# The sampled tokens' attention as a pipeline over batches

## The chip, the cores and the metric

The kernel runs on one core of a Trainium2 chip. The metric is the device time of one execution in microseconds (us), from runs on the chip. The core's engines are TensorE (PE), VectorE (DVE), ScalarE (ACT), GpSimd (POOL) and SyncE (SP). Each works through its own list of instructions in order, and an instruction may wait for semaphores that other engines or landed transfers raise. SP computes nothing here: it issues transfers, as GpSimd does too.

## The reference

One inference step of a two-layer decoder in float32: 256 prompt tokens, and 8 batches of 8 sampled tokens each with 2048 past positions in a paged cache. Layer 0 is feed-forward, convolution, feed-forward; then shared keys and values are made, and layer 1 attends in three branches and has two more feed-forward halves. The part that matters is the sampled tokens' attention (16 heads of 64 over 4 key/value groups), cut from the reference:

```python
s_c = einsum('bgzqd,bngd->bgzqn', q, kc) * scale - slopes * dist_c     # 127 compressed blocks
p_c = masked_softmax(s_c, dist_c >= 0)
o_c = einsum('bgzqn,bngd->bgzqd', p_c, vc)
imp = einsum('bgqn,nj->bgqj', p_c.sum(axis=2), overlap)                # importance of 64-row blocks
score = where(forced, FORCE, where(causal, imp, NEG))
_, idx = lax.top_k(score, min(N_SELECT, n_sel))                        # 16 blocks a token and group
o_s = select_attend(q, qpos, idx, kb, vb, slopes)                      # softmax over the chosen blocks
o_w = window_dense(q, qpos, kw, vw, kpos, slopes)                      # softmax over the last 512 rows
o = gates[0] * o_c + gates[1] * o_s + gates[2] * o_w
return o @ w_o
```

Every score has its bias (slope by distance) added before the softmax. A block that isn't among the 16 chosen takes no part in `o_s`.

## The kernel before

The 128 rows of a batch's scores are 16 heads by 8 tokens. Its score matrix `S` lies in SBUF, 128 rows by 2816 columns in all: 2048 columns against the batch's past pages (`S_SEL`), the new tokens, 512 of the window, and 128 of compressed blocks (`S_CMP`). A block that isn't chosen is not skipped: a large negative number (the *drop*) is added to its 64 columns.

The batch loop holds five programs, one an engine, that meet by semaphores. PE, in `batch_scores` and `batch_values`: it turns (transposes) the batch's 16 key pages and then the window's keys, four tiles of 128 x 128 into one PSUM bank at a time (`turn_keys`, L943); ACT and DVE copy these to `KTb`. A *chunk* (L937) is two matmuls that multiply the queries `qbd` with 512 columns of turned keys. Chunk 0, the small scores, takes the new tokens and the compressed keys; chunks 1 to 4 the pages; chunk 5 the window. From the compressed probabilities come the importance sums (L968) and the importance (L974), from which DVE finds the 16 best by two rounds of `max` and makes the drop. DVE adds the bias to each chunk on its way from PSUM (L1878), adds the drop over the 2048 columns (L1907), takes the maximum (L1909, L1902), ACT exponentiates with the sum beside it (L1361), and DVE scales all columns by gate over sum (L1916, L1917). PE turns the probabilities in six groups (`turn_probs`, L922), ACT copies them to `PT`, and `batch_values` (L986) multiplies them with the values of new rows, compressed blocks, window and the 16 V pages, in one accumulation. The output is copied (L1366), turned (L1005) and copied to `oT` (L1928). Then the output projection starts, with its halves of high and low parts (ACT L1382, DVE L1542), after its weight slab has been split (ACT L1045, DVE L1406).

What sets the order is only the order in which each engine's program is written. PE turns the last batch's probabilities among the next batch's keys, so a little of the next batch runs beside the last one; but `S`, the queries and the statistics exist once. Key pages are fetched by SP, value pages by GpSimd, both by `load_pages` (L329 reads one page number, L331 issues the page); it waits for one semaphore for a whole batch of 16 pages. The window of a batch, 1 MB of keys and values, is issued by SP behind the batch's key pages (L464), into two slots.

Earlier in the program, the compression stage gathers cached rows by indirect transfers on GpSimd (L504), in a loop over halves of a batch, each with a copy of eight columns of row numbers to `cslot` (L499); ACT copies from them (L1131).

Of the kernel before, what the change touches and what calls it, by code (L numbers as in the profile page):

```python
# [57 lines left out]
S_SEL, S_NEW, S_WIN, S_WNEW, S_CMP = 0, PAST, PAST + TS, PAST + TS + WIN, PAST + 2 * TS + WIN  # L58
S_COLS = S_CMP + P
CREDIT = 2  # L60


def host_constants():
# [39 lines left out]
        ("sel_bias", sel_bias), ("cmp_bias_p", cmp_bias_p.reshape(P, -1)),  # L103
    ]
# [55 lines left out]
def program(nc, ins, outs, where):  # L160
    with ExitStack() as ctx:
# [43 lines left out]
        cslot = sb("cslot", P, CS, dt=I32)  # L205
# [23 lines left out]
        def slab_views(*shape):  # L229
# [40 lines left out]
        qbd = area(GF, 8192 + KT * T + 23 * P, 2, P)  # L270
        selb = area(HF, 0, PAST)
        KTb = area(SF, 0, 2, PAST)
        S = area(SF, 4096, S_COLS)
        KTw = area(SF, 4096 + S_COLS, 2, WIN)
        osb = tmp[:, 0, 0:P]
        ips = tmp[:, 1, 0:P]
        wst = [W[:, u, :].rearrange("p (r c) -> p r c", r=WR) for u in range(2)]
# [20 lines left out]
            conv_step ln_step hist_out cen_ready idx_ready slot_ready rt_turned rt_ready rl_ready vnew_ready  # L298
# [4 lines left out]
            s_scores s_biased c_max c_exp c_scaled imp_sum imp_sumout imp_ready s_max s_exp s_scaled pt_turned  # L303
            pt_out o_ready o_copied o_turned o_out qbd_ready selb_loaded ptrow_loaded y_turned y_out pool_step""".split()
# [4 lines left out]
        gathered = [sem("gathered0"), sem("gathered1")]  # L309
        half_used = [sem("half_used0"), sem("half_used1")]  # L310
        K_loaded, V_loaded, K_used, V_used = map(sem, ("K_loaded", "V_loaded", "K_used", "V_used"))
        V_last_loaded = sem("V_last_loaded")
        win_loaded = [sem("win_loaded0"), sem("win_loaded1")]
        win_used = [sem("win_used0"), sem("win_used1")]
# [1687 lines left out]
```

## Time and profile before

| | us |
|---|---|
| median of 3 runs (1906.7 to 1912.01) | 1906.74 |
| profiled execution | 1903.35 |
| its span | 1901.5 |
| mean granted clock, share of full | 0.934 |

| engine | busy us | share of the span |
|---|---|---|
| PE, matmuls | 1729.9 | 91% |
| DVE | 1178.8 | 62% |
| ACT | 720.4 | 38% |
| POOL | 217.7 | 11% |

The times come from runs without a profile, the rows below from one profiled execution whose own time is in the table. Busy time is that of instructions that compute or, on GpSimd, issue a transfer; a PE that is busy isn't necessarily at its full clock, and shares over the whole span are averages over stages with quite different limits. Most of the span is the matmuls of the feed-forward stages.

### The profile page before, as it was taken

The numbers are of one execution on the slowest core, as the hardware profiler recorded it, in microseconds if no ns is written. First come the engines' busy times: TensorE is split into PE (matmuls) and PEld (weight loads), VectorE is DVE, ScalarE is ACT, GpSimd is POOL, SyncE is SP. The second block draws the span as 40 slices with busy tenths as digits, with TensorE's granted clock in tenths as the row PEclk, the third lists the DMA queues.
The fourth block names the chain that finished last, engine by engine and source line by source line (L and its number), as shares of the span: only waits on it lengthen the run. The fifth ranks groups of instructions, "written<-read, shape, count | busy, mean of one in ns | idle before, by whom it ended". The sixth has DMA issues, their size and how long they took to land.

```text
span 1901.5 us, 35340 instructions
## 1 busy us (share of the span) xinstructions
PE 1729.9 (91%) x12409; PEld 1599.1 (84%) x12409; DVE 1178.8 (62%) x2082; ACT 720.4 (38%) x1090; POOL 217.7 (11%) x294
## 2 busy tenths in 40 slices
PE   6999999999999699999999999988857666999996
PEld 5999998788787699999999999976635545899995
DVE  6665565788886776655456655315566665766644
ACT  4332343555555443333233333235323424333321
POOL 0000021344453000000010000011003321000000
PEclk9999999899999899999999999957878888999998
DMA  5556575344445545545455545631035556455452
GB/s 145 155 152 170 146 203 148 105 116 124 120 126 209 172 124 142 153 137 155 128 159 148 154 129 156 128 97 41 7 117 191 180 176 183 125 155 144 130 152 66
DMA packets 368061, 264.72 MB, mean 139 GB/s; under 512 B 30880, under 2 KB 350867, under 8 KB 366689
## 3 DMA queue, kind: packets, MB, share of 16 engines
q1 hardware_dynamic: 350640, 202.77, 38.5%
q0 software_dynamic: 17344, 60.89, 10.2%
q8 instruction: 53, 0.87, 0.2%
q14 instruction: 24, 0.19, 0.0%
HBM read 259.95 MB, written 12.64 MB: 143 GB/s over the span
## 4 chain that ended last, share of the span: by engine, by line
PE 83%; DVE 8%; ACT 3%; issue 3%; SPq 1%; DMA 1%; DVEq 0%; POOL 0%; ACTq 0%
PE PSA L562 23%; PE PSA L564 22%; PE PSA L563 22%; PE PSA L673 3%; PE PSA L943 2%; PE PSA L937 2%; PE PSA L922 1%; PE PSA L870 1%; DVE small L1909 1%; PE PSA L813 1%; DVE S_f L1907 1%; DVE S_f32r L1406 1%; PE PSA L704 1%; PE PSA L703 1%; DVE S_f L1878 1%
## 5 line engine op out<-in xcount | busy, mean ns | idle before, releaser
L562 PE MATMUL PSA<-H_f32r,S_f32r 128*128 128x320 f32 (+1 forms) x1984 | 656.8, 331 | 25.3 <-DVE H_f32r L1542 24.3
L564 PE MATMUL PSA<-H_f32r,S_f32r 128*128 128x320 f32 (+1 forms) x1984 | 642.3, 324 | 0.0
L563 PE MATMUL PSA<-H_f32r,S_f32r 128*128 128x320 f32 x1728 | 539.9, 312 | 0.0
L1406 DVE TENSOR_TENSOR S_f32r<-W,S_f32r 128x2048 fp32r<-128x2048 f32 (+1 forms) x178 | 365.0, 2051 | 120.3 <-ACT S_f32r L1045 112.7
L562 PEld LDWEIGHTS PSA<-H_f32r,S_f32r 128*128 128x128 f32 x1984 | 379.3, 191 | 36.4 <-issue 23.5
L1045 ACT ACTIVATE S_f32r<-W 128x2048 fp32r<-128x2048 f32 (+1 forms) x178 | 305.2, 1714 | 272.7 <-PE PSA L564 260.3
L564 PEld LDWEIGHTS PSA<-H_f32r,S_f32r 128*128 128x128 f32 x1984 | 378.8, 191 | 11.9
L563 PEld LDWEIGHTS PSA<-H_f32r,S_f32r 128*128 128x128 f32 x1728 | 329.8, 191 | 0.5 <-issue 0.2
L563 PE MATMUL PSA<-G_f32r,S_f32r 128*128 128x320 f32 (+1 forms) x960 | 320.2, 334 | 0.0
L562 PE MATMUL PSA<-G_f32r,S_f32r 128*128 128x320 f32 x704 | 217.7, 309 | 1.2 <-DVE S_f32r L1406 1.2
L564 PE MATMUL PSA<-G_f32r,S_f32r 128*128 128x320 f32 x704 | 217.6, 309 | 0.0
L1078 ACT ACTIVATE tmp<-tmp 128x320 f32<-128x320 f32 x96 | 45.4, 472 | 443.5 <-DVE tmp L1476 443.5
L563 PEld LDWEIGHTS PSA<-G_f32r,S_f32r 128*128 128x128 f32 x960 | 182.0, 190 | 5.9
L1476 DVE TENSOR_TENSOR tmp<-PSA,stat 128x320 f32<-128x320 f32 x96 | 47.2, 491 | 181.9 <-PE PSA L564 181.0
L1649 DVE SCALAR_TENSOR_TENSOR H_f<-G_f,wdw,H_f 128x256 f32<-128x256 f32 x480 | 152.3, 378 | 0.0
L504 POOL DMA_INDIRECT G_f<-in_cache_kv,cslot x128 | 128.2, 1002 | 48.9 <-issue 35.8
L562 PEld LDWEIGHTS PSA<-G_f32r,S_f32r 128*128 128x128 f32 x704 | 132.2, 188 | 1.4 <-issue 1.4
L564 PEld LDWEIGHTS PSA<-G_f32r,S_f32r 128*128 128x128 f32 x704 | 132.2, 188 | 0.0
L331 POOL DMA_DIRECT2D G_f<-in_cache_kv x112 | 62.4, 557 | 504.8 <-issue 504.8
L1137 ACT ACTIVATE H_f32r<-PSA 128x512 fp32r<-128x512 f32 x128 | 76.7, 599 | 114.0 <-PE PSA L673 113.4
L1639 DVE TENSOR_TENSOR G_f32r<-PSA,H_f32r 128x512 fp32r<-128x512 f32 x128 | 88.3, 690 | 47.4 <-ACT H_f32r L1137 47.4
L673 PEld LDWEIGHTS PSA<-const,W 128*128 128x128 f32 (+1 forms) x576 | 73.9, 153 | 25.8 <-issue 4.7
(259 smaller groups left out, 1890.7 us busy)
## 6 DMA issues: line engine op xcount, KB each, us to landing
W<-in_w_ff_in SPq DMA_DIRECT2D x176, 512.0 KB, 5.0
W<-in_w_ff_out SPq DMA_DIRECT2D x64, 704.0 KB, 4.5
G_f<-in_cache_kv SPq DMA_DIRECT2D x144, 128.0 KB, 2.4
G_f<-in_cache_kv POOLq DMA_DIRECT2D x112, 128.0 KB, 3.0
W<-in_w_pw SPq DMA_DIRECT2D x16, 512.0 KB, 5.1
W<-in_state_kv_win SPq DMA_DIRECT2D x8, 1024.0 KB, 6.7
out_win_sample<-in_state_kv_win POOLq DMA_DIRECT2D x1, 8064.0 KB, 9.7
W<-in_w_kv SPq DMA_DIRECT2D x6, 1024.0 KB, 5.0
```

What stands on the lines that cost most here:

```text
L331: eng.dma_start(page[:, k, :], src).then_inc(loaded, 16)
L504: pool.indirect_dma_start(out=STG[u][:, s, :], out_offset=None, in_=pairs, in_offset=bass.IndirectOffsetOnAxis(ap=cslot[:, 8 * u + s:8 * u ...
L562: pe.matmul(out, w[0], x[0], start=start, stop=False)
L563: pe.matmul(out, w[0], x[1], start=False, stop=False)
L564: return pe.matmul(out, w[1], x[0], start=False, stop=stop)
L673: tr = pe.transpose(PS[5 + c][:, g * n:g * n + n], RL[0:n, c, g * P:g * P + P], ident[0:n, 0:n])
L1045: act.activation(flat_slab[u][HI][:, 0:ph.cols], flat_slab[u][RAW][:, 0:ph.cols], ACT.Copy) \
L1137: act.activation(self.RT[:, j % 2, c, 0:4 * n], PS[5 + c][:, 0:4 * n], ACT.Copy) \
L1406: dve.tensor_tensor(lo, raw, hi, ALU.subtract).then_inc(m["lo_ready"], 1)
L1476: dve.tensor_tensor(tmp[:, u, :], PS[2 * u + gate][:, 0:T], stat[:, 2, :], ALU.mult) \
L1639: dve.tensor_tensor(RTs[1][:, j % 2, c, 0:4 * P], PS[5 + c][:, 0:4 * P], RTs[0][:, j % 2, c, 0:4 * P], ALU.subtract).then_inc(m["rt_ready" ...
L1649: dve.scalar_tensor_tensor(o, x(b * TAPS_AT_ONCE + (a + 1)), wdw[:, bass.ds(b * (TAPS_AT_ONCE * KT) + (a * KT + KT + k), 1)], o, ALU.mult, ...
```

## The change

It touches two stages.

In the compression stage GpSimd's loop with its copies of row numbers is written out: pairs of gathers, each waiting for ACT's and DVE's reading of the buffer from a batch before.

In the sampled tokens' attention all five programs are written out over the 8 batches and reordered. `S`, the queries and the statistics exist twice. PE's list interleaves three batches: chunks and probabilities of batch b, turned keys, small scores and importance of batch b+1, values and the turned output of batch b-1. The numbering of chunks is shifted: the small scores have a function of their own, chunks 0 to 3 are the pages, chunk 4 the window. The drop isn't added by DVE any more: it is turned by PE (`turn_drop`), and two further matmuls in each of chunks 0 to 3 multiply 32 of its rows with a 0/1 table of the columns of each block (`block_keys`), accumulating in the same bank. Bias and running extremum are one DVE pass (`minus_biased`, a negated sum with its minimum), and the exponential gets a scale of -1. The probabilities aren't scaled: the three branches' outputs lie side by side in PSUM, and `combine` multiplies them by their factors and adds them.

Pages are fetched by fours (`load_quad`, one load of four page numbers without a check of bounds, a semaphore for each four). The windows are fetched by GpSimd into three slots (one is a buffer of another stage).

```diff
-        def load_pages(eng, b, c, page, used, count, loaded):
-
-            eng.wait_ge(used, count)
-            eng.sem_inc(m["passed"], 1)
-            for k in range(NPAGE):
-                n = eng.value_load(ptrow[0:1, bass.ds(b * NPAGE + k, 1)], min_val=0, max_val=NPOOL - 1)
+        def load_quad(eng, b, i, c, page, loaded):
+
+            _, numbers = nc.values_load_multi_w_load_instructions(
+                ptrow[0:1, b * NPAGE + QUAD * i:b * NPAGE + QUAD * i + QUAD], engines=[eng.engine], min_val=0,
+                max_val=NPOOL - 1, skip_runtime_bounds_check_because="a page table holds numbers of pages of the pool")
+            for k, n in enumerate(numbers, QUAD * i):
                 src = cache[bass.ds(n, 1), :, c, :, :].rearrange("a t g d -> t (a g d)")
-                eng.dma_start(page[:, k, :], src).then_inc(loaded, 16)
-
+                eng.dma_start(page[:, k, :], src).then_inc(loaded[i], 16)
...
-            def load_keys(i, off):
-
-                b, u = i * 2 + off, off % 2
-                load_pages(sp, b, 2, kpg, K_used, b + 1, K_loaded)
-                sp.wait_ge(win_used[u], i + (off // 2 + 1))
-                sp.sem_inc(m["passed"], 1)
-                sp.dma_start(W[:, u, :], ins["state_kv_win"].rearrange("b (p r) c g d -> b p (r c g d)", r=WR)
-                             [bass.ds(b, 1)].rearrange("a p c -> p (a c)")).then_inc(win_loaded[u], 16)
...
-            load_pages(sp, NB - 1, 3, kpg, K_used, NB + 1, V_last_loaded)
+            for i in range(QUADS):
+                load_quad(sp, 0, i, 2, kpg, K_loaded)
+            sp.wait_ge(m["pc_added"], 1)
+            sp.dma_start(block_keys, ins["const"][:, const.shape[1] + PAST + 512:]).then_inc(m["blocks_loaded"], 16)
+            for b in range(1, NB):
+                for i in range(QUADS):
+                    sp.wait_ge(K_used, QUADS * (b - 1) + i + 1)
+                    load_quad(sp, b, i, 2, kpg, K_loaded)
...
-            with pool.Fori(0, NB) as b:
-                for u in range(2):
-                    pool.wait_ge(half_used[u], b + 1)
...
+            for b in range(NB):
+                for j in range(CS // 2):
+                    if b:
+                        pool.wait_ge(m["rl_ready"], (b - 1) * 16 + 2 * j + 2)
+                    for s in range(2 * j, 2 * j + 2):
...
-            load_pages(pool, 0, 3, vpg, V_used, 1, V_loaded)
+            pool.wait_ge(m["lo_ready"], PH["q"].end + CREDIT)
+
+            def load_window(b):
+                src = ins["state_kv_win"].rearrange("b (p r) c g d -> b p (r c g d)", r=WR)[b]
+                pool.dma_start(W_slots[wslot[b]], src).then_inc(win_loaded[wslot[b]], 16)
+
+            load_window(0)
+            load_window(2)
+            for i in range(QUADS):
+                load_quad(pool, 0, i, 3, vpg, V_loaded)
...
-            with pool.Fori(1, NB - 1) as b:
-                load_pages(pool, b, 3, vpg, V_used, b + 1, V_loaded)
+            pool.wait_ge(m["oP_turned"], 4)
+            pool.wait_ge(m["stored"], 16 * (4 + NB))
+            pool.wait_ge(m["kv_stored"], 16)
+            load_window(1)
+            for b in range(1, NB):
+                if b > 2:
+                    pool.wait_ge(win_used, b - 2)
+                    load_window(b)
+                for i in range(QUADS):
+                    if b < NB - 1:
+                        pool.wait_ge(V_used, QUADS * (b - 1) + i + 1)
+                        load_quad(pool, b, i, 3, vpg, V_loaded)
...
+                i, q = r // 2, r % 2
+                if r == 2 * QUADS:
+                    pe.wait_ge(win_loaded[wslot[b]], 16 * wturn[b])
+                elif q == 0:
+                    pe.wait_ge(K_loaded[i], 16 * QUAD * (b + 1))
+                if r > 1:
+                    keys_out(b, r - 2)
+                elif b:
+                    keys_out(b - 1, r + TURNS - 2)
+                for c in range(QUAD):
+                    src = kpg[:, QUAD * i + c, q * P:q * P + P] if i < QUADS else wst[b][:, c, q * P:q * P + P]
+                    mm = pe.transpose(PS[q][:, c * P:c * P + P], src, ident)
+                    if r and q == 0 and c == 0:
+                        mm.then_inc(K_used, 1)
+                mm.then_inc(m["kt_turned"], 1)
+
...
+            def turn_drop(b):
+                pe.wait_ge(m["drop_ready"], b + 1)
+                pe.transpose(PS[4][:, 0:P], dropx, ident).then_inc(m["drop_turned"], 1)
+
...
+            def chunk(b, c):
+
+                n, u = CHUNKS * b + c, b % 2
+                if n > 1:
+                    pe.wait_ge(m["s_biased"], n - 1)
+                keys_out(b, 2 * c)
+                keys_out(b, 2 * c + 1)
+                bank = PS[2 + n % 2]
+                for q in range(2):
+                    half = slice(q * HD, q * HD + HD)
+                    keys = KTb[:, q, 512 * c:512 * c + 512] if c < QUADS else KTw[:, q, :]
+                    mm = pe.matmul(bank[half, :], qbd[:, u, q, half], keys, start=True, stop=c == QUADS)
+                if c < QUADS:
+                    pe.wait_ge(m["drop_out"], b + 1)
+                    blocks = slice(32 * c, 32 * c + 32)
+                    for q in range(2):
+                        half = slice(q * HD, q * HD + HD)
+                        mm = pe.matmul(bank[half, :], dropT[blocks, half], block_keys[blocks, :], start=False, stop=True)
+                mm.then_inc(m["s_scores"], 1)
...
+            def values(b):
...
+                pe.wait_ge(m["pt_out"], GROUPS * (b + 1))
+                if b:
+                    pe.wait_ge(m["o_out"], 2 * b)
...
                 for k in range(NPAGE):
-                    mm = value(7 + k, P, page[:, k, :], last=k == NPAGE - 1)
+                    if k % QUAD == 0:
+                        pe.wait_ge(loaded[k // QUAD], 16 * QUAD * turn)
+                    mm = value(AT_SEL, k, P, page[:, k, :], last=k == NPAGE - 1)
+                    if k > QUAD and k % QUAD == 1:
+                        mm.then_inc(V_used, 1)
                 mm.then_inc(m["o_ready"], 1)
...
+            def turn_out(b):
+                pe.wait_ge(m["o_combined"], b + 1)
+                pe.matmul(PS[7][0:HD, 256:384], osb, ident, start=True, stop=True).then_inc(V_used, 1)
+                pe.matmul(PS[7][HD:P, 256:384], osb, ident, start=True, stop=True).then_inc(m["o_turned"], 1)
+
+            small_scores(0)
+            turn_quad(0, 0)
+            turn_quad(0, 1)
+            importance_sum(0)
+            turn_quad(0, 2)
+            importance(0)
+            turn_quad(0, 3)
+            pe.wait_ge(m["blocks_loaded"], 16)
+            turn_drop(0)
+            turn_quad(0, 4)
+            for b in range(NB):
+                more = b + 1 < NB
+                chunk(b, 0)
+                chunk(b, 1)
+                if more:
+                    small_scores(b + 1)
+                    turn_quad(b + 1, 0)
+                chunk(b, 2)
+                if more:
+                    turn_quad(b + 1, 1)
+                chunk(b, 3)
+                if more:
+                    importance_sum(b + 1)
+                chunk(b, 4)
+                if more:
+                    importance(b + 1)
+                if b:
+                    values(b - 1)
+                if more:
+                    turn_quad(b + 1, 2)
+                turn_probs(b, 0)
+                turn_probs(b, 1)
+                if b:
+                    turn_out(b - 1)
+                if more:
+                    turn_quad(b + 1, 3)
+                turn_probs(b, 2)
+                turn_probs(b, 3)
+                if more:
+                    turn_drop(b + 1)
+                    turn_quad(b + 1, 4)
+                turn_probs(b, 4)
+                turn_probs(b, 5)
+            values(NB - 1)
+            turn_out(NB - 1)
...
+            def exps(x, bias, total):
+                return act.activation(x, x, ACT.Exp, bias=bias, scale=-1.0, accum_out=total)
...
+            def exps_sel(b):
+                u = b % 2
+                act.wait_ge(m["s_biased"], CHUNKS * b + QUADS)
+                exps(S_all[0][u], small[:, 2 + u, 4:5], small[:, u, 5:6]).then_inc(m["s_exp"], 1)
...
+            for b in range(NB):
+                more = b + 1 < NB
+                if more:
+                    keys(b + 1, 0)
+                    keys(b + 1, 1)
+                    exps_cmp(b + 1)
+                    keys(b + 1, 2)
+                    keys(b + 1, 3)
+                    importance_sum(b + 1)
+                exps_sel(b)
+                exps_win(b)
+                if more:
+                    keys(b + 1, 4)
+                for g in range(4):
+                    probs_out(b, g)
...
+            def minus_biased(out, scores, bias, first, low_):
+
+                return dve.tensor_tensor_reduce(out, scores, bias, -1.0, first, ALU.add, ALU.min, low_)
...
+            def combine(b):
+                u = b % 2
                 settle()
-                dve.tensor_scalar(S[:, S_WIN:S_CMP], S[:, S_WIN:S_CMP], small[:, 0, 13:14], None, ALU.mult)
-                dve.tensor_scalar(S[:, 0:S_WIN], S[:, 0:S_WIN], small[:, 0, 12:13], None, ALU.mult) \
-                    .then_inc(m["s_scaled"], 1)
-                assert steps[1] - sbase == SSTEPS
...
+                dve.wait_ge(m["o_ready"], b + 1)
+                did(dve.tensor_tensor(oparts, PS[7][:, 0:3 * HD].rearrange("p (r d) -> p r d", r=3),
+                                      small[:, u, 12:15].rearrange("p (r a) -> p r a", a=1).broadcast_to([P, 3, HD]),
+                                      ALU.mult))
+                settle()
+                dve.tensor_reduce(osb, oparts.rearrange("p r d -> p d r"), AX_X, ALU.add).then_inc(m["o_combined"], 1)
-
...
-                sblk = S[:, 0:PAST].rearrange("p (j l) -> p j l", l=SB)
-                drop = imp[:, 3, 0:NSEL - 1].rearrange("p (j a) -> p j a", a=1).broadcast_to([P, NSEL - 1, SB])
-                did(dve.tensor_tensor(sblk, sblk, drop, ALU.add))
...
-                dve.tensor_reduce(small[:, 0, 1:2], S[:, 0:S_WIN], AX_X, ALU.max, negate=True) \
-                    .then_inc(m["s_max"], 1)
```

Place one is GpSimd's list, where window b now stands. Before, SP issues the window (L464) behind the last key page of the batch (`in_cache_kv`, L331); `win_used0` is raised by the values of an earlier batch that read the slot, and the next batch's pages follow (`K_used`). SP, before:

```order
L331 ISA
L331 DMA G_f<-in_cache_kv 128x256
L464 DMA W<-in_state_kv_win 128x2048 [waits win_used0]
L468 UNCONDITIONAL_BRANCH
L468 ISA
L329 ISA [waits K_used]
L329 TENSOR_LOAD ptrow
L329 ISA x2
L331 ISA
L331 DMA G_f<-in_cache_kv 128x256
```

GpSimd after, the end of batch 2's value pages, window 3 and the first pages of batch 3; `V_used` is raised by PE in the values of the batch before and in the turn of its output:

```order
L340 TENSOR_LOAD ptrow [waits V_used]
L345 ISA
L345 DMA G_f<-in_cache_kv 128x256
L345 ISA
L345 DMA G_f<-in_cache_kv 128x256
L345 ISA
L345 DMA G_f<-in_cache_kv 128x256
L345 ISA
L345 DMA G_f<-in_cache_kv 128x256
L541 DMA rows<-in_state_kv_win 128x2048 [waits win_used]
L340 TENSOR_LOAD ptrow [waits V_used]
L345 ISA
```

The window moved from SP's list, behind key pages, to GpSimd's, behind the value pages of the batch before and their waits.

Place two is PE's list around the turned window keys, which wait for the window (`win_loaded0`). Before, they follow the turned key pages of the same batch, and the importance and the chunks follow (`kt_out` are the copies of turned keys, `s_biased` those of scores). PE, before:

```order
L943 MATMUL PSA<-const,W 128x128 [waits kt_out0,win_loaded0]
L943 MATMUL PSA<-const,W 128x128 x3
L943 MATMUL PSA<-const,W 128x128 [waits kt_out1]
L943 MATMUL PSA<-const,W 128x128 x3
L968 MATMUL PSA<-const,S_f 128x128 [waits c_scaled]
L937 MATMUL PSA<-S_f,G_f 64x512 [waits s_biased,kt_out1,kt_out0]
L937 MATMUL PSA<-S_f,G_f 64x512
L974 MATMUL PSA<-const,tmp 128x33 [waits imp_sumout]
```

PE after, the same place (L967 turns keys, L988 the drop, L1024 probabilities, L1001 are scores, L1007 the drop's matmuls):

```order
L1024 MATMUL PSA<-const,S_f 128x128 x3
L988 MATMUL PSA<-const,G_f 128x128 [waits drop_ready]
L967 MATMUL PSA<-const,W 128x128 [waits kt_out1,win_loaded0]
L967 MATMUL PSA<-const,W 128x128 x3
L967 MATMUL PSA<-const,W 128x128 [waits kt_out1]
L967 MATMUL PSA<-const,W 128x128 x3
L1024 MATMUL PSA<-const,S_f 128x128 [waits pt_out,s_exp]
L1024 MATMUL PSA<-const,S_f 128x128 x3
L1024 MATMUL PSA<-const,S_f 64x128 [waits pt_out,s_exp]
L1001 MATMUL PSA<-S_f,G_f 64x512 [waits kt_out0,s_biased]
L1001 MATMUL PSA<-S_f,G_f 64x512
L1007 MATMUL PSA<-H_f,G_f 64x512 [waits drop_out]
```

The next batch's window keys now stand ahead of this batch's last two groups of probabilities; the next batch's chunks follow, each with two matmuls for the drop. The values and the first turned key pages of the order above stand earlier in the same iteration.

## Rows read from the trace of the kernel before

**Rows 1.** The page's first line: the whole execution.

```profile
span 1901.5 us, 35340 instructions
```

**Rows 2.** The gathers' line (L504), who waited for it: us, times.

```profile
  ACT W L1131: 0.5, 1
```

**Rows 3.** Timeline, first small scores and tail: start, us, engine, line, operation, tiles, idle before.

```profile
1365.85 0.69 PE L937 MATMUL PSA<-kT,G_f 128*64 128x64 f32 x8 [2.40 <-DVE G_f L1833]
...
1600.90 1.91 ACT L1045 ACTIVATE S_f32r<-W 128x2048 fp32r<-128x2048 f32 x1 [1.55 <-DMA W<-in_w_o]
1602.84 2.29 DVE L1406 TENSOR_TENSOR S_f32r<-W,S_f32r 128x2048 fp32r<-128x2048 f32 x1 [6.74 <-ACT S_f32r L1045]
...
1606.01 2.99 ACT L1382 ACTIVATE H_f32r<-H_f 128x320 fp32r<-128x320 f32 x8 [1.54 <-DVE H_f L1928]
```

**Rows 4.** Windows: one batch, and the start of the next.

```profile
core 0: us, PE busy (x) PEld busy (x) DVE busy (x) ACT busy (x) POOL busy (x), PEclk, DMA share, GB/s
1450.70:1480.10 29.40, 20.02 (x284) 14.25 (x284) 18.30 (x43) 10.05 (x20) 8.98 (x17) 0.85 0.56 179
1480.20:1484.10 3.90, 3.86 (x25) 3.09 (x26) 2.10 (x11) 1.19 (x4) 1.61 (x4) 0.50 0.68 197
```

**Rows 5.** Chain of waits in that batch: start, us, engine, tile, line.

```profile
1470.74 2.29 DVE S_f L1907
...
1473.06 2.36 DVE small L1909
```

**Rows 6.** Lines by form, all eight batches: busy us, mean ns, idle before.

```profile
L1878 DVE TENSOR_TENSOR S_f<-PSA,H_f 128x512 f32<-128x512 f32 x32 | 21.3, 686 | 12.9 <-PE PSA L937 12.9
...
L1361 ACT ACTIVATE S_f<-S_f,small 128x2112 f32<-128x2112 f32 x8 | 16.4, 2055 | 29.7 <-DVE small L1909 29.7
```

**Rows 7.** Timeline of PE in that batch.

```profile
1450.78 1.68 PE L922 MATMUL PSA<-const,S_f 128*64 128x128 f32 x7 [2.04 <-DVE S_f L1917]
1452.39 0.70 PE L937 MATMUL PSA<-kT,G_f 128*64 128x64 f32 x8
1452.87 0.64 PE L937 MATMUL PSA<-kcT,G_f 128*64 128x128 f32 x4
...
1454.35 1.91 PE L943 MATMUL PSA<-const,G_f 128*128 128x128 f32 x8
...
1456.91 1.04 PE L943 MATMUL PSA<-const,G_f 128*128 128x128 f32 x8
...
1458.25 1.14 PE L943 MATMUL PSA<-const,G_f 128*128 128x128 f32 x8
1459.22 0.60 PE L922 MATMUL PSA<-const,S_f 128*128 128x128 f32 x4
...
1462.10 0.39 PE L968 MATMUL PSA<-const,S_f 128*128 128x128 f32 x2
...
1464.44 1.94 PE L937 MATMUL PSA<-S_f,G_f 128*64 128x512 f32 x8
...
1471.05 0.43 PE L986 MATMUL PSA<-rowsS,G_f 64*32 64x64 f32 x16 [1.75 <-DMA G_f<-in_cache_kv]
...
1471.99 1.97 PE L986 MATMUL PSA<-G_f 128*32 128x64 f32 x128
```

**Rows 8.** Timeline of GpSimd, a value page in that batch.

```profile
1453.56 0.54 POOL L331 DMA_DIRECT2D G_f<-in_cache_kv  x1 [0.69 <-issue]
```

**Rows 9.** Lines of page issues (L329, L331) and L517: ns min/median/max, first and last.

```profile
L329 POOLq FUSED_REGOPS  x208: 46/152/173, 1267.0 to 1585.9; - x104
...
L329 POOLq TENSOR_LOAD <-ptrow x112: 284/295/488, 1266.1 to 1585.6; - x112
...
L331 POOL DMA_DIRECT2D G_f<-in_cache_kv x112: 536/536/998, 1268.0 to 1586.7; - x112
...
L517 POOL DMA_DIRECT2D out_conv_sample<-rows x8: 497/513/534, 586.1 to 589.6; - x8
```

**Rows 10.** The window's transfers (L464).

```profile
DMA to landing us min/median/max: 4.9/6.7/7.6
```

More of the change, by code:

```diff
@@ L980, in batch_values, with small_scores @@
-            def batch_values(i, off, page=vpg, loaded=None):
-                b, u = i * 2 + off, off % 2
-                def value(c, n, v, first=False, last=False):
+            def small_scores(b):
+                u = b % 2
+                pe.wait_ge(m["qbd_ready"], b + 1)
+                if b:
+                    pe.wait_ge(m["drop_out"], b)
+                for at, n, keys in ((0, TS, lambda q: kT[:, 0, q, SEQ:]), (TS, TS, lambda q: kT[:, 1, q, SEQ:]),
+                                    (2 * TS, P, lambda q: kcT[:, b, q, :])):
+                    for q in range(2):
+                        half = slice(q * HD, q * HD + HD)
+                        mm = pe.matmul(PS[4][half, at:at + n], qbd[:, u, q, half], keys(q), start=True, stop=True)
+                mm.then_inc(m["sm_scores"], 1)
@@ new lines, in act_program @@
+            keys(0, 0)
+            keys(0, 1)
+            exps_cmp(0)
+            keys(0, 2)
+            keys(0, 3)
+            importance_sum(0)
+            keys(0, 4)
+            drop_out(0)
+            for b in range(NB):
[13 more added lines that the diff above has]
+                    probs_out(b, g)
+                if more:
+                    drop_out(b + 1)
+                for g in range(4, GROUPS):
+                    probs_out(b, g)
@@ new lines, in chunk @@
+            def chunk(b, c):
+                n, u = CHUNKS * b + c, b % 2
+                at = small[:, 2 + u, c + (c == QUADS):]
+                if c and c < QUADS:
+                    dve.wait_ge(m["s_biased"], n)
+                else:
+                    dve.wait_ge(m["sm_biased"], b + 1)
+                dve.wait_ge(m["s_scores"], n + 1)
+                out, bias = (Ssel[:, TS + 512 * c:TS + 512 * c + 512], selb[:, 512 * c:512 * c + 512]) if c < QUADS else \
+                    (Swin[:, TS:TS + WIN], cn("win_bias"))
+                minus_biased(out, PS[2 + n % 2][:, :], bias, at[:, 0:1], at[:, 1:2]).then_inc(m["s_biased"], 1)
@@ new lines, in out @@
+            def out(b):
+                dve.wait_ge(m["o_turned"], b + 1)
+                for g in range(2):
+                    half = slice(g * HD, g * HD + HD)
+                    src = PS[7][half, 256:384].rearrange("p (q g z r) -> p g q z r", q=2, g=2, z=NZ)[:, g, :, :, :]
+                    dst = oT[half, :, SEQ + b * NQ:SEQ + b * NQ + NQ].rearrange("p (q z) r -> p q z r", q=2)
+                    dve.tensor_copy(dst, src).then_inc(m["o_out"], 1)
+            queries_of(0)
+            small_biased(0)
@@ new lines, in dve_program @@
+            scaled_cmp(0)
+            keys(0, 5)
+            select(0)
+            for r in range(6, TURNS):
+                keys(0, r)
+            queries_of(1)
+            for b in range(NB):
+                more = b + 1 < NB
+                chunk(b, 0)
+                chunk(b, 1)
+                if more:
+                    small_biased(b + 1)
+                chunk(b, 2)
+                if more:
+                    scaled_cmp(b + 1)
+                chunk(b, 3)
+                chunk(b, 4)
+                if more:
+                    select(b + 1)
+                if b:
+                    combine(b - 1)
+                if more:
+                    keys(b + 1, 5)
+                weights(b)
+                if b:
+                    out(b - 1)
+                if b + 2 < NB:
+                    queries_of(b + 2)
+                if more:
+                    for r in range(6, TURNS):
+                        keys(b + 1, r)
@@ L1937, in dve_program @@
             low(0, PH["o"].base + 1, PH["o"].cols)
-            batch_out(NB - 1)
-            steps[0], steps[1] = 0, sbase + NB * SSTEPS
+            combine(NB - 1)
+            out(NB - 1)
             for k in range(KT):
```

396 lines of the change are left out of this document (152 added, 244 removed).

## The prediction

> **What bounds the kernel now.** I read the span and the totals first, then the windows by batch, the chain of waits and the timeline of one batch, last the lines that issue transfers. The profiled execution took 1903.35 us, its span 1901.5 [rows 1]; the median of the runs stands 3.4 above it. Of the two places that the change touches, the compression stage hides its gathers: in all of it one wait of ScalarE, 0.5 us, was for them [rows 2]. The other is the sampled tokens' attention, from the first scores against the prompt's keys at 1365.85 to the first half of o rows at 1606.01: 240.1 us [rows 3]. Eight batches and some 10 us of first turns and last output make that up: about 28.7 a batch (the one shown, a longer one, 29.4): PE is busy 20.0 of them, VectorE 18.3, ScalarE 10.1, GpSimd 9.0, the DMA engines 0.56 [rows 4]. No engine is full, since a batch is serial: in the chain the drop (2.29) and the maximum over 2112 columns (2.36) stand alone [rows 5], then the exponential of 2.06 follows, which waits for that maximum [rows 6], then the scaling of the probabilities, for which PE idled 2.04 us before the first turn [rows 7]. After such idling PE has the 1.2 GHz level: eight turns take 1.91 us at 1454.35 and 1.04 at 1456.91 [rows 7], and 3.9 us on end had a granted clock of 0.50 [rows 4].
>
> **What a batch costs after.** PE's order is now one interleaved list, so I add PE by rows at full clock [rows 7]. A chunk's scores are four of the records that take 1.94 for eight: 0.97, some 0.9 in a row with others. The drop by matmul puts the same again on chunks 0 to 3: 1.8 each, +3.6 us of PE in a batch. Chunks 8.1, five quads of turned keys at 1.04 = 5.2, six groups of turned probabilities at 0.60 = 3.6, importance twice 0.39, small scores 0.6 (0.70 and 0.64 at half clock), values from 1471.05 to 1473.96 = 2.9, the output's turn 0.4: 21.6. Each row ends with a tail of about 0.17 that the next overlaps (1458.25 and 1.14 pass 1459.22 by so much), some 18 times: 18.5. VectorE loses the drop, both maxima, the scaling and the scaled gates, and gains a combine of about 0.9; some 12.5 us. ScalarE keeps about 11. With 1.5 us for waits a batch in which nothing else is late takes 20.
>
> The pass that adds bias and finds the maximum has no row. It is bounded by the addition alone, 0.69 for 512 columns, and twice that, 1.4 [rows 6]; I take 1.0. Either lies beside the 1.8 us of a chunk on PE, so it costs nothing; uncovered it would show only after chunk 4, below 1 us a batch. K pages go by quads on SP, which has a whole batch for 16 of them and moves no window any more: nothing. The compression stage's unrolled gathers: nothing, or the 0.5 of rows 2 back; the cover is the work of PE and ScalarE between two pairs.
>
> **The new wait.** GpSimd issues window b behind all four V quads of batch b-1, in order. Each V quad waits until values(b-2) have read the old pages, and values(b-2) stand on PE in iteration b-1. The same iteration's fifth quad, on PE, waits for window b. Queued behind that quad on PE are probabilities 4 and 5 and all of the next batch. Windows 0 to 2 are fetched early, so windows 3 to 7, five iterations, run through this ring. I call A the way from values' sixth page (it releases the first V quad) to the window's landing, B the way from there to the next sixth page.
>
> A: GpSimd's page took 1.23 us (0.54 and 0.69 before it) [rows 8]. Out of the 1.23 go the single TENSOR_LOAD 0.295, and and FUSED_REGOPS 0.152 and 0.046 [rows 9]: 0.74 left, an upper end. The lower end is the transfer instruction itself, 0.536; transfers without register work followed at 0.513 [rows 9]. I take 0.60, since part of the register work ran beside the instruction before: 16 x 0.60 = 9.6. A TENSOR_LOAD of four numbers has no row: between 0.295, one latency, and four times that, 1.18; I take the middle, 0.7, four times: 2.8. The window's instruction 0.54 like a page's, its landing 4.9 to 7.6, median 6.7 with K and V pages beside it [rows 10]; now only the last V pages are beside it, so 5.5. With 0.1 for the release, A = 18.5 (15.3 with every low end, 24.8 with every high one).
>
> The Trainium skill, "Runtime: NRT & Kernel Launch", section "Instruction fetch mechanics", gives about 200 ns per register for such loads, even in bulk, so 0.8 for four; the trace has 295 ns for one, and no row for four. By it A would be 18.9 and the sum 2 us higher. Its "DMA: Bandwidth & Descriptors", section "Anatomy of one DMA — SWDGE (gpsimd) path", makes a transfer 2.0 us plus its bytes over 436 GB/s, an estimate of 4.4 for the 1 MB window, under the least of rows 10; by that alone the sum would be 5.5 us lower.
>
> B: the fifth quad 1.9 and probabilities 4 and 5 in 1.7, both at the 1.2 GHz level [rows 7], since PE has idled: it reaches that quad 6 us after the sixth page and waits 12.5. Then chunk 0, partly at that level, 2.6; chunk 1 1.8; small scores 0.6; quad 1.0; chunk 2 1.8; quad 1.0; chunk 3 1.8; importance 0.4; chunk 4 0.9; importance 0.4; values to the sixth page 1.6: 17.5 with every tail counted, 16.7 taken (16 to 18). A + B = 35.2 a batch, against 28.7 now. So the wait that goes (VectorE's serial passes) is replaced by a longer one.
>
> **The sum** from the first small scores: the first batch's turns, five quads at half clock 9.5, small scores 1.1, importance 0.8: 11.5 with rounding. Batch 0, without values but partly at half clock, 18. Batch 1, 20. Batch 2 to the sixth page, B without the 3.6 and 0.8 of half clock: 12.3. Then A, 18.5, and four times 35.2 = 140.8. After the last window 3.6; batch 7, which turns no keys but waits for its exponential, 16. The tail: ScalarE's split of the first output slab 1.9 and VectorE's low part 2.3 [rows 3] now stand between the probabilities and the last combine, which with turn, copies and hops takes 2.2: 6.4. Together 247.1, 7.0 more than 240.1: 1910.35 for the profiled execution, and with the 3.4 above it **1913.7**.
>
> **Rivals.**
> 1. The window isn't late (faster). All batches take about 21: 11.5 + 18 + 6 x 21 + 16 + 6.4 = 177.9, 62 less: 1844. For it: the long VectorE passes do go. Against it: A would have to be 6 us, and 16 transfer instructions alone are 8.6 [rows 9]. 8%.
> 2. The ring is short: pages at 0.54, the four-number load at 0.3, a landing of 4.9: A + B = 31 to 32. Five times some 4 us: about 1892. It hangs on the low ends all holding together. 9%.
> 3. On the other side, slower: the half clock lasts longer than I count. With it through chunk 1 and the quad behind, chunk 0 costs 1.0 more, chunk 1 1.8, small scores 0.6, the quad 0.9: 4.3 a batch, five times: 1935. For it: PE idles 12.5 us each time, longer than any wait in rows 7. It decides as soon as half clock outlasts chunk 0; in rows 7 it held from 1450.78 to some 1456.9, in rows 4 for 3.9 us. 10%.
> 4. The page's pace isn't set by the register work and stays 1.23: 19.7 instead of 12.4, +7.3 a batch, five times: 1950. 4%.
> 5. The change doesn't do what it says: batches don't overlap, since PE, in order, is held by the window. That is the main case, 69%; with A and B as bounded it reaches from 1898 to 1931, and every end at once would pass that.
>
> **How the numbers follow.** What can be told from no change is 0.3%, 5.7 us, here 1901.0 to 1912.5; the main case's 1913.7 lies just above, and 0.24 us in A + B moves it back in. Of its 69 I put 8 below, 25 within, 36 above. Faster: 8 + 9 + 8 = 25%. Same: 25%. Slower: 36 + 10 + 4 = 50%. The range 1891 to 1937 leaves out rivals 1 and 4, half of 2 and the ends of the main case, 2 in 10 together.
>
> **What would show it.** In the changed profile: the window's transfer on GpSimd right behind the sixteenth V page, the fifth quad's first turn waiting about 12 us for it in five iterations, 35 us apart; the pages 0.6 apart; a chunk with its drop 1.8; the clock at 0.5 for some 5 us after each wait; batches 0 and 1 near 20. A fifth quad without idle time before it, in iterations 2 to 6, proves me wrong, as does a batch bounded by VectorE's new pass, and as do waits for gathers in the compression stage.

## The result, and the profile after

The changed kernel takes 1933.07 us in the median of 4 runs (1927.03 to 1935.98), the kernel before 1907.25 in the same comparison: a ratio of 1.0112 on record, with a 95% interval from 1.0085 to 1.0140 (the quotient of the two medians alone is 1.0135). It is slower, by more than the 0.3% that can be told from no change. The forecast was 1913.7, in a range from 1891 to 1937.

Its profiled execution took 1927.03, 23.7 more than that of before. Nearly all of it lies in one stretch, from the first small scores to the first half of o rows: 1365.27 to 1628.90, 263.6 us, against 240.2 [rows 3]. The sums over that stretch, of the windows view (columns as in [rows 4]), first of the kernel before, then of the one after:

```profile
1365.85:1606.01 240.16, 162.71 (x2272) 114.45 (x2272) 148.62 (x333) 81.84 (x161) 53.72 (x96) 0.85 0.52 162
```

```profile
span 1925.4 us, 34247 instructions
...
1365.27:1628.90 263.63, 189.35 (x2432) 110.56 (x2432) 94.35 (x341) 80.11 (x162) 54.12 (x101) 0.86 0.46 144
```

VectorE lost 54 us of work, as the change promises, and PE gained 27. PE was idle about as long before (77.5 us) as after (74.3), so by these sums alone PE's added work could be the whole loss. The batches show where the idle time now lies; the same view batch by batch:

```profile
1375.70:1394.70 19.00, 18.28 (x119) 9.64 (x118) 11.59 (x45) 8.70 (x18) 0.00 (x0) 1.00 0.40 123
1394.70:1416.70 22.00, 21.81 (x307) 12.65 (x308) 11.63 (x44) 9.72 (x21) 5.24 (x10) 1.00 0.44 125
1416.70:1453.70 37.00, 23.54 (x307) 14.08 (x306) 11.68 (x44) 9.99 (x21) 12.45 (x24) 0.85 0.62 200
1453.70:1490.40 36.70, 24.84 (x307) 14.35 (x308) 11.66 (x43) 9.81 (x21) 9.11 (x17) 0.83 0.44 144
```

Batches 0 and 1 take 19 and 22 us at full clock, faster than the 28.7 of before; from batch 2 on each takes about 37. Some 22 of them are the work that batch 1 shows (21.8 busy); most of the rest is a wait. Who waits, for what, us in total, how often, the longest (the waits of PE from 1400 to 1610):

```profile
PE PSA L967 <- DMA W<-in_state_kv_win: 39.6, 3, 13.9
PE PSA L967 <- DMA rows<-in_state_kv_win: 27.2, 2, 15.8
```

Five waits for a window, 66.8 us together. GpSimd's timeline shows what the window stood behind:

```profile
1432.20 2.32 POOL L345 DMA_DIRECT2D G_f<-in_cache_kv  x4 [11.45 <-PE PSA L1032]
1434.93 2.32 POOL L345 DMA_DIRECT2D G_f<-in_cache_kv  x4 [0.42 <-issue]
1437.67 2.32 POOL L345 DMA_DIRECT2D G_f<-in_cache_kv  x4 [0.42 <-issue]
1440.69 2.32 POOL L345 DMA_DIRECT2D G_f<-in_cache_kv  x4 [0.71 <-issue]
1443.00 0.53 POOL L541 DMA_DIRECT2D W<-in_state_kv_win  x1
1470.43 2.32 POOL L345 DMA_DIRECT2D G_f<-in_cache_kv  x4 [26.89 <-PE PSA L1032]
```

PE's values (L1032) release the first four pages, sixteen pages go out in 10.8 us, and the window follows them. A page takes 0.58 us, a group of four 2.73 with the load of its page numbers. The chain of waits goes through the same places and shows PE on the other side:

```profile
1442.47 0.53 POOL G_f L345
1443.00 7.21 DMA W<-in_state_kv_win
1450.25 1.97 PE PSA L967 x8
1452.22 1.49 PE PSA L1024 x7
1453.71 1.91 PE PSA L1001 x4
1455.62 1.32 PE PSA L1007 x4
1456.94 1.01 PE PSA L1001 x4
1457.95 1.00 PE PSA L1007 x4
```

After the window the turned keys take 1.97 where they take 1.02 elsewhere, and the first chunk 3.2 where it takes 2.0: PE is at its lower level of 1.2 GHz. The windows view gives a granted clock of 0.50 for the first 3.46 us after the wait:

```profile
1450.25:1453.71 3.46, 3.46 (x17) 3.05 (x18) 1.38 (x2) 0.60 (x1) 0.00 (x0) 0.50 0.33 100
```

The trace of before couldn't show three durations, which these lines give (minimum, median, maximum): the load of four page numbers and the pass of bias and minimum with its read of the result, both in ns, and the landing of all eight windows, in us:

```profile
L340 POOLq TENSOR_LOAD <-ptrow x28: 315/321/534, 1266.3 to 1590.3; - x28
...
L1932 DVE DVE_READ_ACCUMULATOR2_ANT small<- x64: 81/83/85, 1366.6 to 1615.1; 128x1 f32 x64
L1932 DVE CUSTOM_DVE_ANT_0 S_f<-PSA,H_f,small x32: 750/751/752, 1378.0 to 1613.4; 128x512 f32<-128x512 f32 x32
...
DMA to landing us min/median/max: 5.2/7.1/10.8
```

The compression stage shows neither gain nor loss: no instruction waits for its gathers any more, the first small scores come 0.6 us earlier, and the time outside the stretch (median less stretch) is 1669.4 us after and 1667.1 before, within 0.3% of the kernel's time.

### The profile page after: what moved, and what is told of

Same layout as the page of the kernel before. It is cut to its first block, busy times and chain, and to the rows that moved or that the text cites. A ratio compares the mean times of both kernels' runs of the same rounds, so it can differ in the third digit from the quotient of the medians.

```text
span 1925.4 us, 34247 instructions
## 1 busy us (share of the span) xinstructions
PE 1755.7 (91%) x12569; PEld 1594.1 (83%) x12569; DVE 1125.2 (58%) x2092; ACT 718.6 (37%) x1090; POOL 225.2 (12%) x285
## 4 chain that ended last, share of the span: by engine, by line
PE 85%; DVE 5%; issue 3%; ACT 3%; DMA 2%; SPq 1%; POOL 0%; POOLq 0%; DVEq 0%; ACTq 0%
PE PSA L583 22%; PE PSA L585 22%; PE PSA L584 22%; PE PSA L694 3%; PE PSA L1001 2%; PE PSA L967 2%; PE PSA L1007 2%; PE PSA L891 1%; DMA W<-in_state_kv_win 1%; DVE S_f32r L1501 1%; PE PSA L1032 1%; PE PSA L834 1%; PE PSA L1024 1%; ACT S_f32r L1130 1%; PE PSA L725 1%
## 5 line engine op out<-in xcount | busy, mean ns | idle before, releaser
L507 POOL DMA_INDIRECT G_f<-in_cache_kv,cidx x128 | 139.0, 1086 | 432.5 <-DVE cidx L1686 266.6
L694 PE MATMUL PSA<-const,W 128*128 128x128 f32 (+1 forms) x576 | 89.4, 279 | 6.3 <-ACT W L1216 3.7
```

The lines of the kernel that those rows point to most:

```text
L507: pool.indirect_dma_start(out=STG[s // 8][:, s % 8, :], out_offset=None, in_=pairs, in_offset=bass.IndirectOffsetOnAxis(ap=cidx[:, b * CS ...
L694: tr = pe.transpose(PS[5 + c][:, g * n:g * n + n], RL[0:n, c, g * P:g * P + P], ident[0:n, 0:n])
```

## The experiments

All keep the whole computation. The theory is that the waits form a ring: window b stands behind GpSimd's value pages of batch b-1, these wait for the values of batch b-2, and PE runs those behind its wait for window b-1. A round then takes as long as the way once around. The chief rival is that PE's added work, the drop's matmuls, makes the kernel slower by itself, and the wait only covers it. Times are medians; the stretch is that of the profiled execution, as above; the ratio is to the kernel before.

| kernel | us (lowest to highest) | ratio, interval | stretch |
|---|---|---|---|
| changed | 1933.07 (1927.03 to 1935.98) | 1.0112, 1.0085 to 1.0140 | 263.6 |
| window a batch ahead (1) | 1864.43 (1858.88 to 1865.07) | 0.9743, 0.9687 to 0.9800 | 192.5 |
| window half way (2) | 1911.09 (1903.64 to 1915.98) | 0.9997, 0.9969 to 1.0024 | 240.4 |
| window on SP (3) | 1862.43 (1857.42 to 1863.55) | 0.9735, 0.9678 to 0.9791 | 191.3 |
| drop on VectorE (4) | 1905.34 (1897.18 to 1909.92) | 0.9960, 0.9929 to 0.9990 | 232.5 |
| 1 and 4 (5) | 1843.00 (1840.97 to 1848.81) | 0.9647, 0.9611 to 0.9682 | 172.6 |
| PE kept busy (6) | 1927.44 (1921.38 to 1938.88) | 1.0108, 1.0054 to 1.0163 | 259.9 |
| 1, two passes (7) | 1863.43 (1858.15 to 1866.78) | 0.9748, 0.9710 to 0.9786 | 193.2 |
| 5, drop later (8) | 1837.95 (1831.99 to 1844.93) | 0.9635, 0.9592 to 0.9678 | 167.7 |
| 8, window on SP (9) | 1840.65 (1836.95 to 1841.53) | 0.9639, 0.9607 to 0.9671 | 166.9 |

The stretch is the sharper measure. It began at 1365.3 in the changed kernel's profile and between 1365.7 and 1377.5 in the others, though the code ahead of it is the same in all of them.

**1. The window a batch ahead.** Only GpSimd's order changes:

```diff
-                if b > 2:
-                    pool.wait_ge(win_used, b - 2)
-                    load_window(b)
+                if 2 < b + 1 < NB:
+                    pool.wait_ge(win_used, b - 1)
+                    load_window(b + 1)
```

> The changed kernel, with one move in GpSimd's list: each window from the third on is issued one batch earlier, behind the value pages of batch b-2 instead of b-1. Theory (ring): the five waits for a window in iterations 2 to 6 go, batches 2 to 6 fall from some 37 us to the 22.0 of batch 1, and PE has no half clock there: the changed profile's stretch of 263.6 us becomes 10.5 + 18.9 + 6 x 22 + 17 + 6 = 184, the time about 1850 (1840 to 1865). Rival A (PE's added work, the drop's matmuls above all, makes it slower and the window only covers it): the time stays above 1900. Rival B (a window on GpSimd's queue is slow wherever it stands, since value pages are moved at the same time): some waits stay, 1870 to 1900.

It took 1864.43, at the upper edge of what was expected; the stretch is 8 us longer than the 184 of the forecast and began 7.6 later than the changed kernel's. Against that kernel the stretch fell by 71 us: PE's idle time by 61.3 (the 66.8 of waits go, 5.5 of others come), its busy time by 9.8. The whole stretch and two batches of it in the windows view:

```profile
1372.84:1565.37 192.53, 179.51 (x2432) 103.46 (x2432) 93.96 (x341) 79.37 (x161) 54.31 (x101) 0.98 0.63 198
...
1447.19:1469.71 22.52, 22.08 (x307) 12.75 (x308) 11.59 (x44) 9.70 (x21) 8.43 (x16) 1.00 0.72 231
1469.71:1491.67 21.96, 21.77 (x306) 12.61 (x308) 11.55 (x44) 9.69 (x21) 8.23 (x16) 1.00 0.72 243
```

In these two PE is busy all but 0.2 to 0.4 us and at full clock; no wait for a window is left. The chief rival falls: with every matmul of the drop still there, the kernel is faster than the one before, by 2.6%.

**2. The window half way.** It is issued behind two of the four fours of pages:

```diff
-                if b > 2:
-                    pool.wait_ge(win_used, b - 2)
-                    load_window(b)
                 for i in range(QUADS):
+                    if i == 2 and 2 < b + 1 < NB:
+                        pool.wait_ge(win_used, b - 1)
+                        load_window(b + 1)
                     if b < NB - 1:
```

> The changed kernel, with the window issued between the second and the third four of the value pages of batch b-1, instead of behind all four. Ring: each of five waits is shorter by two fours of pages, 2.73 us each in the changed profile, so 5.5 x 5 = 27 less: about 1904 (1898 to 1912). Rival (the window lands late because the transfers are, not because it is issued late): within 10 us of the changed kernel.

1911.09, 22 less; the stretch is 23.3 shorter, 4.7 for each of five waits, where two fours of pages are 5.5. PE's five waits for a window are 43.7 together, 23.1 less than the 66.8:

```profile
PE PSA L967 <- DMA W<-in_state_kv_win: 26.1, 3, 9.4
PE PSA L967 <- DMA rows<-in_state_kv_win: 17.6, 2, 9.1
```

The wait follows the place in the list, nearly in proportion, as the ring has it.

**3. The window on SP.** GpSimd issues only value pages; SP issues window b behind the key pages of batch b:

```diff
                     load_quad(sp, b, i, 2, kpg, K_loaded)
+                if b > 2:
+                    sp.wait_ge(win_used, b - 2)
+                    src = ins["state_kv_win"].rearrange("b (p r) c g d -> b p (r c g d)", r=WR)[b]
+                    sp.dma_start(W_slots[wslot[b]], src).then_inc(win_sp[wslot[b]], 16)
...
```

> The changed kernel, with windows 3 to 7 issued by SP behind the key pages of their own batch, a whole batch ahead of their use, in the other kind of queue. Ring: the same as the window moved ahead on GpSimd, about 1850, within 6 us of it. Rival B (the queue matters, not the place in the order): clearly faster than the window moved ahead on GpSimd, by 15 us or more.

1862.43, 2 us from experiment 1, with overlapping intervals. It is the place in the order, not the queue.

**4. The drop on VectorE**, in the changed kernel's order of windows. The bias plus the drop is written to the score buffer ahead of the scores; PE's turn of the drop, its copy and two matmuls in each of four chunks go:

```diff
...
-                    for q in range(2):
-                        half = slice(q * HD, q * HD + HD)
-                        mm = pe.matmul(bank[half, :], dropT[blocks, half], block_keys[blocks, :], start=False, stop=True)
...
+            def fill(b, c):
...
+                did(dve.tensor_tensor(out, bias, drop, ALU.add))
...
```

> The changed kernel with its order of windows, but the drop added by VectorE to the bias ahead of the scores (four passes of 512 columns a batch into the score buffer), instead of two matmuls in each of four chunks; the drop's turn and copy go too. Ring with the drop's matmuls inside it: a batch is 4 x 1.0 us and a turn shorter wherever it stands, 8 x 4.2 = 34 less: about 1899 (1892 to 1906). Rival A (PE's added work is the whole loss of 24 us): 1903 or less too, but then the window moved ahead should bring nothing. Rival C (the wait for the window swallows it, as that is set by transfers alone): only batches 0, 1 and 7 gain, 12 us: 1920.

1905.34, 28 less; the stretch is 31.1 shorter. From one batch's small scores to the next it is 15.9 instead of 18.9, 19.4 instead of 22.0, and in the ring 31.5 to 33.9 instead of 35.5 to 38.2: the drop's matmuls are a part of the ring, and without them it is shorter by their length, about 4 us. PE's five waits for a window are as long as before the edit, 67.0 together:

```profile
PE PSA L967 <- DMA W<-in_state_kv_win: 40.8, 3, 13.7
PE PSA L967 <- DMA rows<-in_state_kv_win: 26.2, 2, 14.2
```

So both causes are real, and neither alone makes the kernel slower than the one before: with the drop's matmuls and no late window the ratio is 0.9743, with the late window and no such matmuls 0.9960. The window's place is worth 71 us of the stretch, the drop's matmuls 31.

**5. Both together.**

> The window issued a batch ahead and the drop added to the bias by VectorE, both together. With the ring gone PE sets the pace (22.1 of 22.5 us busy at full clock in the kernel with the window ahead), so the drop's 4 x 1.0 us and its turn come off every batch: 18.3 a batch, 8 x 4.2 = 34 less than the 1864 of the window ahead: about 1831 (1825 to 1842). Rival A (transfers take over: 5 MB a batch, DMA engines 0.72 busy at 22.5 us, would be 0.88 at 18.3, and value pages come late): a batch stays near 21, about 1852. Rival B (VectorE's four more passes stand between scores and exponential): 1842 to 1850.

1843.00, 1 us above the main forecast's range and inside rival B's: the stretch is 20 shorter than experiment 1's, not 34, so the two gains add up to 91 of 102 us. A batch takes 19.8, with PE busy for 17.6 of it. The waits of PE from 1400 to 1530:

```profile
PE PSA L967 <- DVE S_f L1989: 10.2, 7, 1.7
PE PSA L1028 <- issue: 3.2, 4, 1.7
```

Turned keys wait for a copy of keys (L1989) that stands in VectorE's list behind the new passes. That is rival B's kind of wait, at another place than it named.

**8. The same, with the passes put later**, two behind the last copies of keys and two beside the chunks (the edit against experiment 5):

```diff
+                if b:
+                    fill(b, 2)
                 chunk(b, 2)
...
+                if b:
+                    fill(b, 3)
                 chunk(b, 3)
...
-                    for r in range(6, TURNS, 2):
-                        if r < TURNS - 2:
-                            fill(b + 1, 0)
-                            fill(b + 1, 1)
-                        else:
-                            fill(b + 1, 2)
-                            fill(b + 1, 3)
+                    for r in range(6, TURNS):
                         keys(b + 1, r)
-                        keys(b + 1, r + 1)
+                    fill(b + 1, 0)
+                    fill(b + 1, 1)
```

> The window ahead and the drop on VectorE, with the drop's four passes put in other places of VectorE's list: two behind the copies of the last turned keys, two beside the chunks that need them. In the profile of the first version PE waited 10.2 us, 7 times, for a copy of turned keys that stood behind such passes. If that wait is what was missing of the expected 34 us: a batch 18.6 instead of 19.8, 1843 becomes 1834 (1829 to 1838). If late value pages set the pace there (the DMA engines 0.80 to 0.84 busy), the time stays within 4 us of 1843.

1837.95. Against experiment 5 the times overlap and don't tell them apart; the stretch is 4.9 shorter. The waits of the same 130 us:

```profile
PE PSA L1028 <- DMA G_f<-in_cache_kv: 6.9, 2, 5.0
PE PSA L1028 <- issue: 3.3, 3, 1.7
...
PE PSA L967 <- DVE S_f L1989: 1.5, 5, 0.3
```

The wait for the copies is nearly gone (10.2 to 1.5), and batches 2 to 4 are 18.0 to 18.6 apart, where experiment 5 has 19.4 to 19.9. The two waits for value pages (6.9) aren't new: they stand at 1521 and 1527, in the last iteration, and experiment 5 has two of 5.8 together at 1533 and 1538, behind the 130 us shown. Over the whole stretch the waits for copies fell by 8.7 us (11.6 to 2.9), and PE's idle time by 5.6; other waits took back the rest. This is the lowest median here, 3.65% under the kernel before; experiment 9 can't be told from it.

**9. And the window on SP.**

> The same, with windows 3 to 7 on SP's queue behind the key pages of their batch, so that GpSimd issues value pages alone. If GpSimd's list of pages and windows makes the value pages late: another 0.5 to 1 us a batch, 4 to 8 less than the kernel with the windows on GpSimd. If the transfers share the DMA engines anyway and the issue doesn't matter: within 4 us of it.

1840.65: no difference that the times could tell, and a stretch 0.8 shorter. GpSimd's issue isn't what makes the value pages late there. The DMA engines' load rose from 0.52 over the stretch of the kernel before to 0.72 over that of experiment 8, and around the two waits in the last iteration, where SP issues the output weights beside the last pages, the windows view has it at 1.05, no less than full:

```profile
1513.00:1527.00 14.00, 6.26 (x174) 3.16 (x176) 4.76 (x12) 2.91 (x4) 3.27 (x7) 0.83 1.05 248
```

Whether this load makes the pages late wasn't tried by itself.

**6. PE kept busy through the wait:**

```diff
                     turn_drop(b + 1)
+                    if b > 1:
+                        pe.wait_ge(m["s_biased"], CHUNKS * (b + 1) - 1)
+                        for _ in range(88):
+                            pe.transpose(PS[2 + CHUNKS * (b + 1) % 2][:, 0:P], ident, ident)
                     turn_quad(b + 1, 4)
```

> The changed kernel, with 88 turns of the identity on PE (some 11 us of work, into a score bank that the next chunk overwrites) between the drop's turn and the wait for the window, in iterations 2 to 6: PE doesn't idle there. If the 1.2 GHz level after the wait is part of the loss: the fifth quad 1.0 instead of 1.97, two groups of probabilities 0.76 instead of 1.49, chunk 0 with its drop 2.0 instead of some 2.9: 2.6 a batch, 13 less, about 1920 (1914 to 1926). If the level brings nothing or the added turns outlast the wait: 1933 or more.

1927.44, above the range that was expected, and its own range covers that of the changed kernel: the times don't tell. The timeline of PE says that the added turns ended before the window came, so PE idled 1.7 to 6.0 us all the same (88 turns took 9.8 us, the waits 13.4 on the mean). The turned keys after four of the five waits:

```profile
1450.59 1.97 PE L967 MATMUL PSA<-const,W 128*128 128x128 f32 x8 [3.01 <-DMA W<-in_state_kv_win]
...
1487.41 1.09 PE L967 MATMUL PSA<-const,rows 128*128 128x128 f32 x8 [1.73 <-DMA rows<-in_state_kv_win]
...
1560.93 1.09 PE L967 MATMUL PSA<-const,W 128*128 128x128 f32 x8 [3.60 <-DMA W<-in_state_kv_win]
...
1598.22 1.97 PE L967 MATMUL PSA<-const,rows 128*128 128x128 f32 x8 [5.98 <-DMA rows<-in_state_kv_win]
```

After two of the five waits the turned keys ran at full rate, and the stretch is 3.8 shorter. The lower level's price is read better from PE's busy time over the stretch: 189.35 in the changed kernel and 179.51 in experiment 1, for as many instructions of the same kinds: 10 us (9 against experiment 3's 180.41).

**7. Two passes for bias and minimum**, in experiment 1's order:

```diff
-                minus_biased(out, PS[2 + n % 2][:, :], bias, at[:, 0:1], at[:, 1:2]).then_inc(m["s_biased"], 1)
+                did(dve.scalar_tensor_tensor(out, PS[2 + n % 2][:, :], -1.0, bias, ALU.mult, ALU.subtract))
+                settle()
+                did(dve.tensor_reduce(at[:, 1:2], out, AX_X, ALU.min))
+                settle()
+                dve.tensor_tensor(at[:, 1:2], at[:, 1:2], at[:, 0:1], ALU.min).then_inc(m["s_biased"], 1)
```

> The window issued a batch ahead, and bias and minimum of each 512 columns in separate passes (0.7 each, and a small minimum of two columns), as the upper end of the prediction had it, instead of one of 0.75 and 0.08. If the single pass is covered by PE's work on a chunk, as the prediction has it: VectorE goes from 11.6 to some 16 of 22.5 us and the time stays within 6 us of 1864 (only the last pass of a batch shows, under 1 us). If the single pass is what made the pipeline short: five passes by 0.8 in each batch, 8 x 4 = 32 more, about 1896.

1863.43 against 1864.43. VectorE's work in a batch rises from 11.6 to 15.1 us beside the same 21.8 of PE:

```profile
1448.00:1470.50 22.50, 21.81 (x304) 12.49 (x303) 15.13 (x48) 9.75 (x20) 8.42 (x16) 1.00 0.70 230
```

The single pass is covered by PE's work, and saves nothing here.

## Why the prediction was right, and where its size was off

- **The new wait** was right in place, count and cause: five waits, the window right behind the sixteenth page, 13.4 us on the mean where 12.5 were forecast, and batches 35.5 to 38.2 apart where 35.2 were. Experiments 1 and 2 show that its cause is the place in GpSimd's list.
- **The term that was mis-sized is PE's work in a batch.** The prediction added the rows to 21.6 and then took off 18 tails of 0.17, for 18.5. Batch 1 shows 21.81 busy at full clock. The tails must not be taken off that way: four of a chunk's records come 1.01 apart in the chain, scores and drop alike, so a chunk with its drop is 2.0, not 1.8. Of the 16.5 us by which the sum (247.1) falls short of 263.6 about 15 lie where this term stands: batch 1 2.0, batch 7 2.8 (with half clock in it), batch 0 0.9, B, 18.0 to 19.2 instead of 16.7, in four rounds 6.9, and the front of batch 2 2.2.
- **A** came out near because its errors went both ways, which is luck. From the first page's issue to the window's landing the first four rounds took 17.7 us on the mean, the prediction's terms give the same, and the last round took 19.8. The pages were 0.58 (0.60 forecast) and the load of four numbers 0.32 (0.7: too careful), but the landing, with the window's own instruction in it, was 5.5 to 7.6 in these five (6.0). From PE's sixth page to the first page's issue it took 1.0, with the first load in it (0.8).
- **The half clock** (rival 3) was counted about right: 3.46 for keys and probabilities (3.6), chunk 0 from 2.0 to 3.2 (2.6). It didn't last through chunk 1.
- **Rival 1**, the window not late, is what experiment 1 built. Its 1844 was 20 too low, for the same short PE batch (22 to 23 instead of 21) and a stretch that began 7.0 later than in the kernel before. Pages at 1.23 (rival 4) didn't occur, and of rival 2's low ends only the load of numbers came true.
- **Nothing for the rest** held: the new pass (experiment 7), the key pages and the gathers, for which no instruction waited.

The main case was said to reach from 1898 to 1931; the median lies 2 us above it, inside the whole range. The direction was forecast for the right reason, but narrowly: the stretch grew by 23.5 us where the sum has 7.0, and by the prediction's own words 0.24 us in A + B would have moved its number back into no change. That the mis-sized term erred towards too fast, and not too slow, is luck too.

## What to carry to other kernels

When a transfer moves to another engine's list, write down what each instruction ahead of it waits for, and follow these waits back: if the chain comes back to the engine that needs the transfer within the same round, the pipeline is a ring, and its length, not any engine's load, is the time of a round. A place one round earlier in the list cost nothing here and was worth 71 us. And add PE's rows as they stand: work that moves onto the engine that sets the pace, as the drop did, cost its length here in every round of the ring (about 4 us), while a pass saved on the engine beside it was worth nothing where PE's work covered it (experiment 7). Where the other engine's passes stand ahead of something that PE needs, as in experiment 5, they do cost time.

## What the runs showed of the hardware

A TENSOR_LOAD of four numbers took 0.321 us where one took 0.295 [rows 9]: nearly nothing for three more. The 200 ns per register that the prediction cites from the Trainium skill, "Runtime: NRT & Kernel Launch", section "Instruction fetch mechanics", don't hold for these loads; the measurement decides. The window's landing spread from 5.2 to 10.8 us when GpSimd issued it, and from 4.9 to 7.6 when SP did, in the kernel before [rows 10]. And the length of the idle time alone didn't tell the level of PE's clock: in experiment 6 the turned keys ran at full rate after 3.60 us of idling and at half after 3.01.
